# Weight units split in halves, vector rows transposed later, second mean moved, and the sums of squares of the second block on GpSimd

## The diff under test

1. The split of every whole weight unit into high and low parts is done by two instructions on ScalarE and two on VectorE, each of half the columns. In most products TensorE waits for the first half (`lo_half`) ahead of the unit and for the whole (`lo`) at the first chunk of the second half.
2. The rows of small vectors are loaded into another buffer (the end of `work`), and TensorE turns them after the product of the first up unit, not after that of the first gate unit.
3. At a norm of two streams the mean of the second stream is issued after seven chunks of the first unit, not after one chunk of the unit behind it; VectorE takes chunk 7 of the first stream after the variance of the second stream. In the MLA projection the second mean moves from the mla_q2 unit to the mla_q one in front of it.
4. The sums of squares over chunks for the RMS norms of the second block (ctx, lat, rA to rE) are done by GpSimd in its own program, in place of VectorE.

```diff
--- before.py
+++ after.py
@@ -247,13 +251,14 @@
-    def take(self, src, parts=None):
+    def take(self, src, parts=None, half=False):
         j = self.taken
         self.taken += 1
         a, b = src.shape[1], src.shape[2]
         if not self.k.marks.wet:
             self.k.plan.append((parts or [(0, src)], a * b, j, None))
-        self.q.wait_ge(*self.at("lo", j))
+        self.q.wait_ge(*(self.at("lo_half", j, 0) if half else self.at("lo", j)))
         s = j % SPLIT_SLOTS
...
@@ -277,10 +282,12 @@
-    def accumulate(self, hi, lo, out, n_k, x, events, order=None, midway=None, at=None):
+    def accumulate(self, hi, lo, out, n_k, x, events, order=None, midway=None, at=None, unit=None):
         for i, c in enumerate(order or range(n_k)):
             if i == (at or n_k // 2) and midway:
                 midway()
+            if unit is not None and c >= n_k // 2:
+                self.q.wait_ge(*self.at("lo", unit))
             x_c = x(c)
...
@@ -311,18 +318,18 @@
         self.accumulate(hi, lo, [b[:, 0:n] for b in banks], n_k, x, events, order,
-                        midway)
+                        (self.second_mean if self.norming else midway), DC - 1 if self.norming else None, unit)
     def start_products(self, takes, epoch):
         units, all_banks = [], []
         for src, keys in takes:
-            units.append(self.take(src))
+            units.append(self.take(src, half=True))
             all_banks.append([self.bank(*key) for key in keys])
             self.accumulate(*units[-1][1:], [b[:, 0:S] for b in all_banks[-1]], DC, self.inputs(epoch, 0, S),
-                            [() for _ in keys],
-                            midway=self.second_mean if self.norming and len(units) == len(takes) else None, at=1)
+                            [() for _ in keys], None, self.second_mean if self.norming else None, DC - 1,
+                            units[-1][0])
         for (_, keys), (unit, hi, lo), banks in zip(takes, units, all_banks):
...
@@ -393,7 +400,7 @@
         for g, n in enumerate(self.k.row_sizes):
-            self.transpose(ps[:, g * P:g * P + n], self.m["stat"][0:n, 3, g * P:(g + 1) * P],
+            self.transpose(ps[:, g * P:g * P + n], self.k.vectors()[0:n, g * P:(g + 1) * P],
                            *([("full", ("cols",))] if g == 3 else ()))
...
@@ -408,7 +415,6 @@
                     self.first_unit(gate[:, :, 0:2 * P], x, [("gate", 0, 0), ("gate", 0, 1)])
-                    self.columns()
                     names = ["up"]
...
@@ -420,10 +426,12 @@
                     keys = [(name, i, f0), (name, i, f0 + 1)]
-                    unit, hi, lo = self.take(w[:, :, f0 * P:f0 * P + 2 * P])
+                    unit, hi, lo = self.take(w[:, :, f0 * P:f0 * P + 2 * P], half=True)
                     self.product(unit, hi, lo, DC, x, n, keys)
                     self.tick()
-                if i == 0 and f0 == 4:
+                if i == 0 and f0 == 0:
+                    self.columns()
+                elif i == 0 and f0 == 4:
                     self.transpose_in("ctx", 1)
...
@@ -431,13 +439,15 @@
                 for f0, f1 in parts:
-                    unit, hi, lo = self.take(down[:, f0:f1, d0 * P:d0 * P + 2 * P])
+                    unit, hi, lo = self.take(down[:, f0:f1, d0 * P:d0 * P + 2 * P], half=True)
                     if i == 3 and d0 == 0 and f1 == last:
                         self.mean("ctx", 1, self.m["tmp"][:, S:2 * S])
                     for d in range(2):
                         events = ([("full", keys[d])] if f1 == last else []) + ([("used", unit)] if d else [])
                         for f in range(f0, f1):
                             self.q.wait_ge(*self.at("h", i, f))
+                            if f - f0 >= (f1 - f0) // 2:
+                                self.q.wait_ge(*self.at("lo", unit))
                             self.mm3(banks[d][:, 0:n],
...
@@ -917,7 +926,10 @@
                     self.q.wait_ge(*self.at("used", j - SPLIT_SLOTS))
-                self.q.e.activation(hi[:, 0:n], raw[:, 0:n], ACT.Copy).then_inc(*self.mark("hi_split", ("hi", j)))
+                for half in range(2):
+                    part = slice(half * n // 2, (half + 1) * n // 2)
+                    self.q.e.activation(hi[:, part], raw[:, part], ACT.Copy).then_inc(
+                        *self.mark("hi_split", ("hi", j, half)))
                 self.split += 1
...
@@ -1512,9 +1524,11 @@
                 self.q.wait_ge(*self.at("raw", self.place))
-                self.q.wait_ge(*self.at("hi", j))
-                self.q.e.tensor_tensor(lo[:, 0:n], raw[:, 0:n], hi[:, 0:n].bitcast(F32), ALU.subtract).then_inc(
-                    *self.mark("lo_split", ("lo", j)))
+                for half in range(2):
+                    part = slice(half * n // 2, (half + 1) * n // 2)
+                    self.q.wait_ge(*self.at("hi", j, half))
+                    self.q.e.tensor_tensor(lo[:, part], raw[:, part], hi[:, part].bitcast(F32), ALU.subtract).then_inc(
+                        *self.mark("lo_split", ("lo_half", j, half), ("lo", j)))
                 self.split += 1
...
@@ -1577,11 +1591,12 @@
         self.norming = None
-        self.rms_chunks(name, name, layer, shift, 0, (5, 6, 7))
+        self.rms_chunks(name, name, layer, shift, 0, (5, 6))
         for _ in range(self.late):
             self.take()
         self.take(SPLIT_SLOTS - 1)
         self.variance(name, 1, ("mean", name, 1), 1.0, RMS_EPS, S)
+        self.rms_chunks(name, name, layer, shift, 0, (7,))
         self.newton(name, 1, S)
...
@@ -1642,32 +1657,18 @@
-    def feed_norm(self, name, d, streams):
...
-        if d == 0:
-            return
-        total = tmp[:, 0, t0:t0 + n]
-        for s in streams:
-            self.q.wait_ge(*self.at("x_square", name, d, s))
-            self.q.wait_ge(*self.at("sum", name, d - 1, s) if d > 1 else self.at("x_square", name, 0, s))
-        events = [("sum", name, d, s) for s in streams]
-        if d == DC - 1:
-            events += [("total", name, s) for s in streams]
-        self.q.e.tensor_tensor(total, total, tmp[:, d, t0:t0 + n], ALU.add).then_inc(*self.mark("summed", *events))
...
@@ -1847,10 +1845,7 @@
     def context_norm(self, part):
-        if part == 0:
-            for d in range(DC):
-                self.feed_norm("ctx", d, (1,))
-        elif part == 2:
+        if part == 2:
             self.rms_gain("ctx", 0, 0, 1)
...
@@ -2291,10 +2282,41 @@
+    def squares(self, name, d, streams):
+        t0, n = streams[0] * S, S * len(streams)
+        tmp = self.k.tmp_chunks()
+        total = tmp[:, 0, t0:t0 + n]
+        for s in streams:
+            self.q.wait_ge(*self.at("x_square", name, d, s))
+            self.q.wait_ge(*self.at("sum", name, d - 1, s) if d > 1 else self.at("x_square", name, 0, s))
+        events = [("sum", name, d, s) for s in streams]
+        if d == DC - 1:
+            events += [("total", name, s) for s in streams]
+        self.q.e.tensor_tensor(total, total, tmp[:, d, t0:t0 + n], ALU.add).then_inc(
+            *self.mark("squares_summed", *events))
+    def one_stream(self, name, s):
+        for d in range(1, DC):
+            self.squares(name, d, (s,))
+    def both_streams(self, name):
+        for d in range(1, DC - 4):
+            self.squares(name, d, BOTH)
+        for s in BOTH:
+            for d in range(DC - 4, DC):
+                self.squares(name, d, (s,))
     def program(self):
         self.normalise(self.k.dilated_attention())
+        self.one_stream("ctx", 1)
+        self.one_stream("lat", 0)
+        self.both_streams("rA")
         self.normalise(self.k.na_attention())
+        self.both_streams("rB")
+        self.both_streams("rC")
+        self.both_streams("rD")
         self.normalise(self.k.mla_attention())
+        self.one_stream("rE", 0)
...
@@ -2330,7 +2352,7 @@
             for r0, name, n in parts:
-                self.q.e.dma_start(m["stat"][r0:r0 + n, 3, g * P:(g + 1) * P], k.a[name]).then_inc(
+                self.q.e.dma_start(k.vectors()[r0:r0 + n, g * P:(g + 1) * P], k.a[name]).then_inc(
                     *self.mark("rows_landed", ("rows",), by=16))
         self.q.e.dma_start(tok[:, 1], ctx).then_inc(*self.mark("context_landed", ("tokens", 1), by=16))
         self.q.e.dma_start(m["const"][:, :], k.a["k_block1"]).then_inc(*self.mark("table_landed", ("block1",), by=16))
```

More of the change, by code:

```diff
@@ L146, in ps, with vectors @@
         return self.m["banks"][self.use[key]]
+    def vectors(self):
+        return self.m["work"][:, 2 * H_CHUNKS * S - 4 * P:]
     def rows(self):
@@ L303, in project @@
         for c0 in sorted(range(0, n_out, width), reverse=backwards):
-            unit, hi, lo = self.take(view[:, :, c0:c0 + width])
+            unit, hi, lo = self.take(view[:, :, c0:c0 + width], half=True)
             keys = [(*tag, c0 // P + i) for i in range((width + P - 1) // P)]
@@ L769, in mla_mixer @@
         self.project(("mla_q",), w_in[:, 0:256], 256, xq, S)
```

(41 more changed lines are left out.)

## The program it belongs to

```
D_MODEL = 1024; SEQ = 256; CTX_LEN = 256; D_FF = 2816; DEPTH = 2

def rmsnorm(x, g):
    xf = x.astype(jnp.float32)
    y = xf * lax.rsqrt(jnp.mean(xf * xf, axis=-1, keepdims=True) + EPS)
    return (y * g.astype(jnp.float32)).astype(x.dtype)

def swiglu(h, w_gate, w_up, w_down):
    return (jax.nn.silu(h @ w_gate) * (h @ w_up)) @ w_down

def half_ffn(x, shift, scale, gate, g, w_gate, w_up, w_down):
    h = rmsnorm(x, g) * (1 + scale) + shift
    return x + 0.5 * gate * swiglu(h, w_gate, w_up, w_down)
```

## Where the time went without the edit

| what | value |
|---|---|
| median of 3 executions | 2955.1 us (2954.63 to 2955.19) |
| the profiled execution, its time | 2953.22 us |
| the profiled execution, its span | 2951.2 us |
| busy, TensorE matmul (PE) | 2837.3 us, 96% |
| busy, VectorE (DVE) | 1762.8 us, 60% |
| busy, ScalarE (ACT) | 1118.5 us, 38% |
| busy, GpSimd (POOL) | 71.7 us, 2% |
| mean granted TensorE clock | 0.981 |
| HBM read | 433.11 MB, mean 148 GB/s |

### One profiled run, no edit

The page is one execution under the profiler, slowest core; times in us unless marked ns, Lnnn a source line. Parts: engine busy times, 40 slices in busy tenths (PEclk is TensorE's granted clock), DMA queues, the critical chain, the costliest instruction groups (busy, mean ns, idle before and its releaser), DMA issues.

```text
span 2951.2 us, 44301 instructions
## 1 busy us (share of the span) xinstructions
PE 2837.3 (96%) x19106; PEld 2594.6 (88%) x19106; DVE 1762.8 (60%) x2392; ACT 1118.5 (38%) x1491; POOL 71.7 (2%) x52
## 2 busy tenths in 40 slices
PE   8998999999999899899999999999999999989899
PEld 8997999999999799888888868888888888877899
DVE  6767776776454677665555554655557743364553
ACT  4434444444455544332222353321223222245443
POOL 0000000000012000000000030000000000000000
PEclk9999999999999899999999999999999999999999
DMA  8663565767544266443533411434434542232452
GB/s 277 216 210 129 193 218 175 228 218 228 175 148 143 72 221 215 148 144 121 163 119 111 132 38 58 130 128 147 142 111 129 169 152 94 75 95 72 148 186 97
DMA packets 409416, 440.95 MB, mean 149 GB/s; under 512 B 20418, under 2 KB 370054, under 8 KB 409094
## 3 DMA queue, kind: packets, MB, share of 16 engines
q1 hardware_dynamic: 409078, 437.67, 45.9%
q10 hardware_dynamic: 144, 0.46, 0.1%
HBM read 433.11 MB, written 4.98 MB: 148 GB/s over the span
## 4 chain that ended last, share of the span: by engine, by line
PE 81%; DVE 5%; ACT 3%; issue 1%; POOL 0%; DVEq 0%; ACTq 0%
PE bank L265 79%; PE bank L276 1%; ACT hi L920 1%; DVE lo L1516 1%; DVE tmp L1631 0%; ACT in_hi L978 0%; DVE in_lo L1642 0%; DVE tmp L1883 0%; DVE tmp L1670 0%; DVE x L1736 0%; DVE ada_acc L1538 0%; DVE tmp L1905 0%; ACT tmp L988 0%; DVE soft L2031 0%; DVE stat L1616 0%
## 5 line engine op out<-in xcount | busy, mean ns | idle before, releaser
L265 PE MATMUL bank<-in_hi,hi 128*128 128x256 f32 (+1 forms) x3760 | 1199.9, 319 | 56.1 <-DVE in_lo L1642 21.1
L265 PE MATMUL bank<-in_lo,hi 128*128 128x256 f32 (+1 forms) x3760 | 1189.4, 316 | 0.0
L265 PE MATMUL bank<-in_hi,lo 128*128 128x256 f32 (+1 forms) x3760 | 1189.1, 316 | 0.0
L1516 DVE TENSOR_TENSOR lo<-raw,hi 128x2048 fp32r<-128x2048 f32 (+4 forms) x356 | 765.8, 2156 | 465.9 <-ACT hi L920 465.3
L920 ACT ACTIVATE hi<-raw 128x2048 fp32r<-128x2048 f32 (+4 forms) x356 | 639.9, 1802 | 601.2 <-PE bank L265 569.2
L265 PEld LDWEIGHTS bank<-in_hi,hi 128*128 128x128 f32 x3760 | 729.8, 194 | 108.7 <-issue 36.2
L265 PEld LDWEIGHTS bank<-in_lo,hi 128*128 128x128 f32 x3760 | 730.4, 194 | 41.6
L265 PEld LDWEIGHTS bank<-in_hi,lo 128*128 128x128 f32 x3760 | 729.7, 194 | 42.4
L265 PE MATMUL bank<-h_hi,hi 128*128 128x256 f32 (+1 forms) x1608 | 502.2, 312 | 4.1 <-DVE h_lo L1961 2.1
L265 PE MATMUL bank<-h_hi,lo 128*128 128x256 f32 (+1 forms) x1608 | 499.1, 310 | 0.0
L265 PE MATMUL bank<-h_lo,hi 128*128 128x256 f32 (+1 forms) x1608 | 498.9, 310 | 0.0
(11 more groups left out here) (156 smaller groups left out, 1763.9 us busy)
## 6 DMA issues: line engine op xcount, KB each, us to landing
raw<-in_ffn_w_up SPq DMA_DIRECT2D x88, 1024.0 KB, 5.4
raw<-in_ffn_w_gate SPq DMA_DIRECT2D x87, 1024.0 KB, 5.5
raw<-in_ada_w SPq DMA_DIRECT2D x72, 1024.0 KB, 5.2
raw<-in_ffn_w_down SPq DMA_DIRECT2D x64, 1024.0 KB, 5.0
raw<-in_attn_w_qkv SPq DMA_DIRECT2D x36, 1024.0 KB, 5.0
raw<-in_ffn_w_down SPq DMA_DIRECT2D x20, 768.0 KB, 4.5
raw<-in_ab_w_in SPq DMA_DIRECT2D x8, 1024.0 KB, 5.6
raw<-in_ffn_w_down SPq DMA_DIRECT2D x15, 512.0 KB, 3.5
```

Of the source, the lines that this page charges most:

```text
L265: done = self.q.e.matmul(out, lhs, rhs, start=start, stop=stop)
L1516: self.q.e.tensor_tensor(lo[:, 0:n], raw[:, 0:n], hi[:, 0:n].bitcast(F32), ALU.subtract).then_inc(*self.mark("lo_split", ("lo", j)))
```

## Measured

Run time went down by 0.67%.

| | before | after |
|---|---|---|
| median | 2955.14 us (4 runs, 2954.63 to 2955.36) | 2934.36 us (4 runs, 2933.55 to 2935.60) |
| ratio | 1 | 0.9933, 95% interval 0.9922 to 0.9945 |
| profiled execution, its time and span | 2953.22, 2951.2 us | 2935.60, 2933.8 us |
| PE busy | 2837.3 us | 2829.1 us |
| sum of TensorE's waits in the list of waits | 106.2 us | 97.2 us |

The kernel is 20.8 us faster, nearly three times the 7 us that was forecast, and shorter than the 2937 us at the lower end of the range. The rows of PE busy and of the waits tell how: of the 17.4 us that the profiled span lost, 9.0 us are waits, and 8.2 us are PE busy time for the same 19106 matmuls. The work did not change, but the share of it that ran at 1.2 GHz did: the granted clock was 0.984 or 0.985 in each of the four executions after, and 0.979 to 0.982 in the executions of the kernel before.

The account below looks back on a forecast made before the run. The prediction took TensorE to bound the kernel, busy 2837.3 of 2951.2 us; gains of 3.8 + 4 + 0 + 1 + 1 made about 10 us, of which it kept 7: 2948 us, range 2937 to 2959.

Parts of the forecast that it names:

- the low clock: TensorE over the whole kernel: shorter stops also spare a little time at the low clock, -1 us.
- the sums on GpSimd: Sums of squares: single-stream means come later, but VectorE is freed of 3 us in the latent norm; together -1 us.
- the two-stream norms: Four two-stream norms: chunk 5 some 2 us sooner, TensorE often stops 1 to 3 us at chunk 7; even, 0 us.
- Halves: Weight splits: half a unit ends about 1.1 us earlier on VectorE and ScalarE; over eight waits, -4 us.
- The rows: Start of the kernel: TensorE's wait for the last row of small vectors should vanish, -3.8 us.
- GpSimd's price: GpSimd sums: 925 ns for 128x256 against 0.43 us on VectorE, delaying means of single streams by about 0.5 us each.

## Review

### Why the prediction was wrong in size

The forecast was 7 us faster; the kernel is 20.8 us faster (2955.14 to 2934.36 us). The main cause is VectorE work that stood in front of what TensorE waits for, and the low clock that follows such a stop. Moving the sums of squares from VectorE to GpSimd alone made the kernel 12.8 us faster, splitting the weight units in halves alone 9.4 us, turning the rows of small vectors later alone 3.2 us, and moving the second stream's mean ahead alone made it 10.9 us slower. With the mean left where it was, the changed kernel took 2924.05 us. VectorE's total busy time did not fall in the changed kernel (1762.8 to 1769.3 us): what counted is where its work stands.

The steps that failed are three terms of the sum: 1 us for the low clock, 1 us for the sums on GpSimd, and 0 us for the two-stream norms.

- **The low clock was said to give 1 us; it gave 8.2 us.** The forecast held that all that another engine can give lies in the roughly 110 us in which TensorE waits, and priced a wait by its own length with 1 us on top for all. But PE busy fell from 2837.3 to 2829.1 us with the same 19106 matmuls, nearly half of the 17.4 us by which the profiled span shrank. The profile before had the price in view: its granted clock was 0.97 from 1600 to 1660 us, around the first two-stream norm, where TensorE waited 3.5 us, and 0.93 in 25 us behind the context norm, where it waited 2.0 us. The first stretch ran at 1.00 with the sums moved alone, the second in the changed kernel.
- **The sums on GpSimd were said to be worth 1 us; they were worth 12.8 us alone.** The forecast gave a figure to freed VectorE time only in the latent norm, where TensorE was listed as waiting for a sum; at the two-stream norms it set that time off against the moved mean. With the sums moved alone the first three two-stream norms gave 2.9, 3.8 and 2.5 us; at the first the longest wait for a chunk of normed inputs fell from 2.8 to 0.8 us and the clock no longer fell. At the context norm this edit alone lost 6.4 us, of which the down products behind it paid back 4.1 us.
- **The two-stream norms were said to be even, 0 us: the freed VectorE time brings chunk 5 of the normed inputs about 2 us sooner, and the moved mean makes TensorE stop 1 to 3 us at chunk 7.** Both waits came as said at the first such norm: the one at chunk 5 fell from 2.82 to 0.28 us, and the new one at chunk 7 was 2.65 us. The balance was not even. From behind the latent norm to behind the fourth two-stream norm and the MLA projections the changed kernel gained 5.1 us (10.2 to 15.3 us ahead). The two parts are larger than either side of the forecast: the move of the mean cost 10.9 us alone, and 10.4 us by matmul positions in the changed kernel, clock included. Without the move the same stretch gave 16.2 us (10.0 to 26.2 us ahead).
- **Halves: 4 us were forecast for the waits on low parts of weights, and with this edit alone they fell by 4.4 us (10.7 to 6.3 us), yet the kernel gained 9.4 us.** What was missing is what stands behind a split in VectorE's program: waits for sums and for chunks of the layer norms fell by 2.8 us, and PE busy by 3.8 us. In the changed kernel the waits for low parts of weights are 4.1 us; the last 2.2 us of that came with the move of the mean, since without the move they are 6.3 us.
- **The rows: 3.8 us were forecast, right as a wait.** In the changed kernel the start gained 5.7 us, 5.1 us of it still at 52.4 us, as the granted clock in the window from 14 to 60 us rose from 0.96 to 1.00. With this edit alone 1.7 us were lost again, most of it in a new wait of 1.3 us for ScalarE.
- **GpSimd's price was said to be 925 ns for a sum, taken from another operation of the same shape.** It is 721 to 750 ns beside an idle VectorE, and up to 2756 ns beside a VectorE subtract of 128x2048. The means of single streams were not delayed by 0.5 us: the latent norm's wait fell from 5.6 to 4.8 us, and that of the norm behind MLA from 3.8 to 2.4 us. Only at the context norm, where seven sums run back to back with weight splits, was the cost real: with whole subtracts TensorE waited 6.0 us (1.2 us on VectorE before). With VectorE's subtracts in halves beside the moved sums, and no other edit, the sums there took at most 1.52 us and the wait was 3.4 us.

The Trainium skill, "SBUF — State Buffer", section "SBUF: two separate sides", says that a VectorE operation with two SBUF inputs and a GpSimd operation that reads SBUF exclude each other for the whole instruction. The traces here agree: the sum's time follows the length of the subtract beside it, 2070 to 2756 ns with whole subtracts and 1265 to 1522 ns with halves. VectorE loses too: one 128x2048 subtract beside the sums took 2.82 us, where the median of all splits is 2.29 us, and two halves of 128x1024 took 3.42 us in place of 2.35 us.

The Trainium skill, "GPSIMD Engine Reference", section "4.1 Engine selection", puts a two-input elementwise operation at about twice VectorE's time on GpSimd. Here it was 0.74 us against 0.43 us for 128x256, 1.7 times, and 1.30 us against 0.69 us for 128x512, 1.9 times.

What stays open: the three edits without the mean sum up to 25.4 us by their single runs and gave 29.3 us together, and all four sum up to 14.5 us and gave 20.8 us. That the sums wait less behind halves is a likely part of it (TensorE's wait at the context norm is 2.6 us shorter), but the intervals of the single runs, 3 to 4 us to either side, do not settle it, and the kernel with the sums moved and VectorE's subtract in halves alone was only 0.5 us faster than with the sums moved alone. How much of a gain is wait and how much is clock comes from one trace of each kernel.

### What to carry to other kernels

Where one engine bounds a kernel at 96%, look for stretches with a granted clock under 1 beside short waits, and see which feeding engine is full there: freeing that engine pays in wait and in clock, and more than the listed waits for its results say. Price a wait with the slow matmuls behind it. A stretch that gains in a trace may only pay back a loss just ahead of it, so add up from a point ahead of both. Work given to GpSimd beside VectorE is held up less when VectorE's instructions are short (1.27 to 1.52 us for a sum in place of 2.07 to 2.76 us), though the time did not show it here; and before the second stream's variance is put ahead of the first stream's last chunk, see whether TensorE has other work while that chunk is made: here this order alone cost 10 us.

### What the hardware showed that was not expected

- A GpSimd add of 128x256 took 0.72 to 0.75 us alone, 1.00 to 1.02 us beside the conditioning steps of VectorE, 1.27 to 1.52 us beside subtracts of half a unit, and 2.07 to 2.76 us beside subtracts of a whole unit. VectorE paid as well: six conditioning steps took 5.04 us beside the sums and 4.06 us without them.
- In these traces the side that started second paid. At 1596.32 us, in the kernel with the sums moved alone, a GpSimd sum of 128x512 that had started ahead of a split kept its 1.29 us, and the 128x2048 subtract behind it took 2.59 us in place of 2.29 us. In the changed kernel a sum of the same form that started just behind a split, at 1583.95 us, took 2.37 us.
- The place of one matmul and of a few VectorE instructions at four norms changed TensorE's own busy time by 5.8 us for the same 19106 matmuls (2829.1 us with the move of the mean, 2823.3 us without), beside 4.9 us of waits (97.2 and 92.3 us). The timed executions agree: the granted clock was 0.984 to 0.985 with the move and 0.987 to 0.989 without.
- Two instructions of half the columns cost little more than one: a split of 128x2048 took 2.35 us in two parts and 2.28 us in one on VectorE.
